# Two-layer hybrid attention and expert step: seven block products for the grouped-query projection of the sample tiles

**Trace summary.** The page is one execution under the profiler, slowest core; times in us unless marked ns, Lnnn a source line. Parts: engine busy times, 40 slices in busy tenths (PEclk is TensorE's granted clock), DMA queues, the critical chain, the costliest instruction groups (busy, mean ns, idle before and its releaser), DMA issues.

```text
span 1919.3 us, 21443 instructions
## 1 busy us (share of the span) xinstructions
PE 1767.5 (92%) x8548; PEld 973.8 (51%) x8548; DVE 673.2 (35%) x1377; ACT 325.9 (17%) x811; POOL 320.7 (17%) x349
## 2 busy tenths in 40 slices
PE   6999999999999998879889999999999999898887
PEld 2656877885533332323255587778844333332222
DVE  1135556742521222212122455567423222221112
ACT  2232223220310010000032322222112100010001
POOL 0216455330000000000002447533200000000000
PEclk9999999999899999989999999999999999999999
DMA  9236132139599999999961642312548999999997
GB/s 383 88 137 239 67 132 78 67 141 413 216 379 429 428 428 429 428 428 430 424 238 67 244 153 90 121 62 114 219 164 345 406 430 428 428 429 427 429 429 294
DMA packets 59585, 541.14 MB, mean 282 GB/s; under 512 B 7192, under 2 KB 7640, under 8 KB 14560
## 3 DMA queue, kind: packets, MB, share of 16 engines
q1 hardware_dynamic: 57952, 535.65, 67.8%
q0 software_dynamic: 1536, 4.13, 0.6%
HBM read 536.54 MB, written 3.21 MB: 281 GB/s over the span
## 4 chain that ended last, share of the span: by engine, by line
PE 75%; DMA 14%; DVE 4%; SPq 3%; ACT 2%; issue 1%; DVEq 0%; ACTq 0%
PE banks L2301 23%; PE banks L1866 10%; PE banks L1828 8%; DMA ring<-in_w_exp 8%; PE banks L1918 7%; DMA arena<-in_w_exp 4%; PE banks L2222 4%; PE banks L1720 4%; PE banks L1890 4%; SPq L677 3%; PE banks L2384 3%; PE banks L2091 1%; DMA ring<-in_w_att 1%; PE banks L1775 1%; PE banks L2032 1%
## 5 line engine op out<-in xcount | busy, mean ns | idle before, releaser
L2301 PE MATMUL banks<-arena 128*64 128x512 f32 x1616 | 365.7, 596 | 23.7 <-ACT arena L1145 12.1
L2301 PE MATMUL banks<-ring,arena 128*64 128x512 f32 x1456 | 336.1, 606 | 28.0 <-DMA ring<-in_w_exp 18.1
L2301 PEld LDWEIGHTS banks<-arena 128*64 128x64 f32 x1616 | 112.8, 137 | 255.0 <-issue 211.2
L2301 PEld LDWEIGHTS banks<-ring,arena 128*64 128x64 f32 x1456 | 102.8, 139 | 240.9 <-issue 191.5
L1657 DVE TENSOR_TENSOR arena<-banks,arena 32x512 f32<-32x512 f32 (+1 forms) x128 | 87.9, 687 | 276.0 <-PE banks L2301 274.7
L1828 PE MATMUL banks<-ring,arena 128*128 128x384 f32 (+1 forms) x512 | 161.7, 476 | 1.8 <-ACT arena L929 1.8
L1720 PE MATMUL banks<-arena 128*128 128x128 f32 (+3 forms) x740 | 107.1, 280 | 36.4 <-DVE arena L1642 18.5
L1720 PEld LDWEIGHTS banks<-arena 128*128 128x128 f32 (+3 forms) x740 | 83.1, 140 | 100.9 <-issue 41.9
L1828 PEld LDWEIGHTS banks<-ring,arena 128*128 128x128 f32 x512 | 97.2, 192 | 61.7 <-issue 2.7
L1918 PE MATMUL banks<-arena,ring 128*128 128x384 f32 x384 | 126.8, 488 | 0.0
L1137 ACT ACTIVATE arena<-banks 128x512 f32<-128x512 f32 x32 | 19.1, 597 | 515.8 <-PE banks L2301 515.8
(11 more groups left out here) (251 smaller groups left out, 2052.3 us busy)
## 6 DMA issues: line engine op xcount, KB each, us to landing
ring<-in_w_exp SPq DMA_DIRECT2D x75, 2048.0 KB, 29.1
arena<-in_w_exp SPq DMA_DIRECT2D x54, 2048.0 KB, 28.2
arena<-in_w_exp SPq DMA_DIRECT2D x94, 1024.0 KB, 26.7
ring<-in_w_att SPq DMA_DIRECT2D x80, 1024.0 KB, 7.0
ring<-in_w_exp SPq DMA_DIRECT2D x32, 1024.0 KB, 10.2
ring<-in_w_att SPq DMA_DIRECT2D x26, 768.0 KB, 8.3
arena<-in_w_att SPq DMA_DIRECT2D x12, 1024.0 KB, 10.9
ring<-in_w_att SPq DMA_DIRECT2D x8, 672.0 KB, 22.4
```

Of the source, the lines that this page charges most:

```text
L2301: ins = pe.matmul(PS[64 * h:64 * h + 64, bank], lhs(k), slots[i][:, c0:c0 + BF], start=k == 0, stop=k == KC - 1)
```

**Starting point.**

- median of 3 runs: 1918.81 us (1918.07 to 1920.51)
- profiled execution, its own time: 1921.14 us
- span of that execution: 1919.3 us
- TensorE busy (matmuls): 1767.5 us, 92%
- VectorE, ScalarE, GpSimd busy: 673.2, 325.9, 320.7 us
- mean granted TensorE clock: 0.982
- DMA: 541.14 MB, mean 282 GB/s

**Computes.**

```python
h = rmsnorm(x, p['norm1']) * (1.0 + scale1) + shift1
z = h @ p['w_in']
(c_q, c_kv, k_pe, gq, gk, gv, dq, dk, dv, g_mla, g_gqa, g_diff) = jnp.split(z, splits, axis=-1)
...
gq = rmsnorm(gq.reshape(b, t, GQA_HEADS, GQA_DIM), p['gqa_q_norm'])
gk = rmsnorm(gk.reshape(b, t, GQA_KV_HEADS, GQA_DIM), p['gqa_k_norm'])
```

**Patch.** The sample tiles of the grouped-query projection are computed by seven block products for eight (`two` with `GROUPED`): filling 0 holds the first 384 columns of both tiles, filling 1 the second, 28 matmuls of 128x192 each. GpSimd makes the token sums (`tile_sums(l, 1)`) at the head of the layer, the weight sums of the first half (`grouped_sums(l, 0)`) after the rotation of the latent key, those of the second (`grouped_sums(l, 1)`) after the rotation of the queries, step by step as the products of the first half have read the tiles. VectorE takes five of seven products out of PSUM and ScalarE two, where ScalarE took out all. In fillings with no value product ahead of them (0, 1, 3, 5, 7) banks 4 and 5 come one place later in the order, and the transposes of the second modulation block are put on bank 4.

```diff
 FILL = [[] for _ in range(NJ + 1)]
-for _t in range(1, NT):
-    FILL[_t - 1] += [("c1", _t, h) for h in range(2)]
...
+GROUPED = 2
+for _q in range(2):
+    FILL[_q] += [("two", GROUPED, _q, m) for m in PRODUCTS]
...
         if left and left == len(FILL[i]):
-            latest[4], latest[5] = n - 1.6, n - (1.7 if i == 7 else 1.5)
+            late = 0 if i and values_of(i - 1) else 1
+            latest[4], latest[5] = n - 1.6 + late, n - 1.5 + late
             holder.pop(4, None), holder.pop(5, None)
-        b = min((4, 5, 6, 7) if left > 2 else (6, 7), key=lambda x: latest[x])
+        b = 4 if user == ("adat", 1) else min((4, 5, 6, 7) if left > 2 else (6, 7), key=lambda x: latest[x])
...
-        TS = (SUMS[0][0], SUMS[0][1], at(25568, 4, P), SUMS[0][2])
+        TS = [(SUMS[0][0], SUMS[0][1], at(25568, 4, P), SUMS[0][2]),
+              (at(23264, 4, P), at(23776, 4, P), at(24288, 4, P), SUMS[0][2])]
+        WG = tuple(at(3072 + 4 * HALF * n, 4, HALF) for n in range(4))
...
-            def tile_sums(l):
-
-                pool.wait_ge(user_mm.s, user_mm.at(l, USER_AT["gate", 0, 3, M4] + 1))
+            def tile_sums(l, early):
+
+                if early:
+                    pool.wait_ge(ht_act.s, ht_act.at(l, 4 * NT))
+                    pool.wait_ge(ht_dve.s, ht_dve.at(l, 4 * NT))
+                    pool.wait_ge(mod_t.s, mod_t.at(l, 1))
+                else:
+                    pool.wait_ge(user_mm.s, user_mm.at(l, USER_AT["gate", 0, 3, M4] + 1))
...
+            def grouped_sums(l, q):
+
+
+                units = [place[l, ("c1", u)] for u in range(4)]
+                for i, first, load, _ in units:
+                    pool.wait_ge(filled[first].s, 16 * load)
+                b11, b12 = ([columns(units[u][0], q, h) for u in range(2)] for h in range(2))
+                b21, b22 = ([columns(units[u][0], q, h) for u in range(2, 4)] for h in range(2))
+                t1, t2, t3, t4 = ([t[:, 0:2], t[:, 2:4]] for t in WG)
+                if q == 0:
+                    pool.wait_ge(sq2_ok.s, sq2_ok.at(l, 1))
+                else:
+                    pool.wait_ge(user_mm.s, user_mm.at(l, USER_AT["two", GROUPED, 0, M5] + 1))
+                pool.tensor_tensor(t1[0], b12[0], b11[0], ALU.subtract)
+                link(pool.tensor_tensor(t1[1], b12[1], b11[1], ALU.subtract), l)
+                if q:
+                    pool.wait_ge(user_mm.s, user_mm.at(l, USER_AT["two", GROUPED, 0, M6] + 1))
+                pool.tensor_tensor(t2[0], b22[0], t1[0], ALU.subtract)
+                link(pool.tensor_tensor(t2[1], b22[1], t1[1], ALU.subtract), l)
+                if q:
+                    pool.wait_ge(user_mm.s, user_mm.at(l, USER_AT["two", GROUPED, 0, M4] + 1))
+                for u in range(2):
+                    pool.tensor_tensor(t3[u], b22[u], b12[u], ALU.subtract)
+                pool.tensor_tensor(t4[0], b21[0], t2[0], ALU.subtract)
+                pool.tensor_tensor(t4[1], b21[1], t2[1], ALU.subtract).then_inc(two_ok.s, 1)
...
                 elif gate_count(b, u) == 1:
-                    pool.wait_ge(mod_t.s, mod_t.at(l, 1))
+                    pool.wait_ge(user_mm.s, user_mm.at(l, USER_AT["two", GROUPED, 1, M4] + 1))
...
+                tile_sums(l, 1)
                 pool.wait_ge(user_act.s, user_act.at(l, evacuated(USER_AT["c0", 2, 1])))
...
+                grouped_sums(l, 0)
...
+                grouped_sums(l, 1)
                 pool.wait_ge(rg_ok.s, rg_ok.at(l, 1))
...
                     if i == 1:
 
-                        act.wait_ge(user_act.s, user_act.at(l, evacuated(USER_AT["c1", 2, 1])))
+                        act.wait_ge(user_act.s, user_act.at(l, evacuated(USER_AT["c1", 0, 1])))
+                        act.wait_ge(user_dve.s, user_dve.at(l, evacuated(USER_AT["two", GROUPED, 1, M4])))
                         nc.scalar.activation(SQG, ZG[:, :, 0:640], ACT.Square).then_inc(sqg_ok.s, 1)
```

More of the change, by code:

```diff
@@ L399, in packed_vectors @@
     return out
-DVE_LINKS = 139
-POOL_LINKS = 58
+DVE_LINKS = 143
+POOL_LINKS = 64
 def backbone(nc, a):
@@ L599, in backbone @@
         sums_ok, gate_ok, tokens_ok = sem("sums_ok", 11), sem("gate_ok", 11), sem("tokens_ok", 3)
-        tiles_ok, two_ok = sem("tiles_ok", 1), sem("two_ok", 4)
+        tiles_ok, two_ok = sem("tiles_ok", 2), sem("two_ok", 6)
         rows_out, gain_out, g1_in, g2_in = sem("rows_out", 32), sem("gain_out", 64), sem("g1_in", 16), sem("g2_in", 64)
@@ L730, in rotate @@
                 return pool.tensor_tensor(z, t1, t2, ALU.add)
-            def tile_sums(l):
-                pool.wait_ge(user_mm.s, user_mm.at(l, USER_AT["gate", 0, 3, M4] + 1))
+            def tile_sums(l, early):
[5 more added lines that the diff above has]
+                    pool.wait_ge(user_mm.s, user_mm.at(l, USER_AT["gate", 0, 3, M4] + 1))
                 a11, a12, a21, a22 = hT[:, 0:4, P:2 * P], hT[:, 4:8, P:2 * P], hT[:, 0:4, 2 * P:TOK], hT[:, 4:8, 2 * P:TOK]
-                s1, s2, s3, s4 = TS
+                s1, s2, s3, s4 = TS[early]
                 link(pool.tensor_tensor(s1, a21, a22, ALU.add), l)
@@ L854, in _ @@
                 weight_sums(l, 0, 3)
-                tile_sums(l)
+                tile_sums(l, 0)
                 for f in range(2):
@@ L1332, in product @@
                 if key[0] == "two":
-                    c = 768 * b + TOK * u
-                    first, second = ZD[:, 1, c:c + TOK], ZD[:, 2, c:c + TOK]
+                    c, z = (TOK * u, ZG) if b == GROUPED else (768 * b + TOK * u, ZD)
+                    first, second = z[:, 1, c:c + TOK], z[:, 2, c:c + TOK]
                 else:
@@ L1876, in two @@
                 ps = user_bank(l, key)
-                units = [arrived(l, "c2", 4 * f + u) for u in range(4)]
+                early = int(f == GROUPED)
+                units = [arrived(l, "c1", u) if early else arrived(l, "c2", 4 * f + u) for u in range(4)]
                 if m == M5:
-                    pe.wait_ge(tiles_ok.s, tiles_ok.at(l, 1))
-                    pe.wait_ge(two_ok.s, two_ok.at(l, 2 * f + q + 1))
+                    pe.wait_ge(tiles_ok.s, tiles_ok.at(l, 2 - early))
+                    pe.wait_ge(two_ok.s, two_ok.at(l, q + 1 if early else 2 * f + q + 3))
                 a11, a12, a22 = hT[:, 0:4, P:2 * P], hT[:, 4:8, P:2 * P], hT[:, 4:8, 2 * P:TOK]
@@ L1883, in two @@
                                  for u, h in ((0, 0), (2, 0), (2, 1)))
-                t1, t2, t3, t4 = ([t[:, k] for k in range(4)] for t in WT[q])
-                s1, s2, s3, s4 = TS
+                t1, t2, t3, t4 = ([t[:, k] for k in range(4)] for t in (WG if early else WT[q]))
+                s1, s2, s3, s4 = TS[early]
                 lhs, rhs = {M5: (s1, t1), M1: (a11, b11), M2: (a12, b21), M6: (s2, t2), M3: (s4, b22), M7: (s3, t3),
@@ L1940, in fill @@
                 if kind == "c1":
-                    project(l, key, [("c1", u) for u in range(4)], ZG_W, 384, 384 * key[2], key[1],
-                            key[1:] == (2, 1))
+                    project(l, key, [("c1", u) for u in range(4)], ZG_W, 384, 384 * key[2], 0, False)
                 elif kind == "c2":
```

**Effect.** Run time stayed within half a per cent, down by 0.34%.

| | before | changed |
|---|---|---|
| median | 1918.81 us (20 runs, 1911.33 to 1921.63) | 1912.46 us (20 runs, 1902.74 to 1915.86) |
| ratio | | 0.9966, 95% interval 0.9955 to 0.9977 |
| span of the profiled execution | 1919.3 us | 1910.8 us |
| VectorE, GpSimd busy | 673.2, 320.7 us | 691.4, 362.0 us |

What follows compares the result with a forecast made beforehand. The prediction took TensorE, almost without a gap, to bound each layer's attention stage, with the expert weights behind moving along. Its terms, 4.9 + 1.3 + 1.0 - 0.4 = 6.8 us, gave 1912.0 us, range 1908.5 to 1916.5.

Steps and rivals of the forecast that it cites:

- Four fillings at 1.23 us each, 4.9 us: Grouped-query projection in two layers: seven block products for eight ordinary ones take 4 x 1.23 = 4.9 us off TensorE.
- 0.4 us charged for GpSimd's weight sums that barely fit: Second-half sums, 4.1 us on GpSimd, must fit the 4.3 us between fillings 0 and 1; 0.2 us charged per layer.
- 1.3 us in layer 1 for the modulation matmuls, nothing in layer 0: Modulation matmuls no longer wait 1.28 us for ScalarE's copy; a weight transfer takes the gain in layer 0 only.
- 1 us for banks 4 and 5 coming later in fillings 5 and 7: Fillings 5 and 7: the later start on banks 4 and 5 gives 1 us over both layers, a loose estimate.
- The way to the other side, 1920 us by VectorE slowed beside GpSimd: GpSimd's sums slow VectorE's normalisation, softmax and evacuations by some 2 us at four places TensorE waits for: about 1920 us.

Runs made afterwards that it cites:

- the two later traces: The changed kernel run again twice without an edit, each time beside the kernel before: 1908.44 us, ratio 0.9949, and 1909.87 us, ratio 0.9958.

**Why the prediction was right, and where its terms were off.**

**The main cause.** The forecast was a gain of 6.8 us, to 1912.0 us. The change made the kernel 6.5 us faster (1918.81 to 1912.46 us by the medians, ratio 0.9966, interval 0.9955 to 0.9977). Where TensorE's clock holds, the part of both layers between the latent transposes and the differential projection is 8.2 to 8.3 us shorter in two traces of the changed kernel. Seven block products for eight in the two fillings of the grouped-query projection (a filling is the list of matmuls TensorE works at during one job's softmax), 9.10 and 9.18 us for 10.32 and 10.34 us, are 2 x (1.22 + 1.16) = 4.8 us of it. Most of the rest is the new order of banks in the later fillings, where PSUM banks 4 and 5, which the preparation of the next job uses too, come one place later: the changed kernel with this order in fillings 0 and 1 alone gained 5.3 us there, 2.8 us less than the changed kernel in the trace beside it. TensorE is the path there, and everything behind, the transfers of expert weights too, moved along: in the first trace the lead of 4.90 us at the differential projection of layer 0 was still 4.85 us at the latent transposes of layer 1. In the two later traces it grew there from 5.3 to 11.2 us and from 5.6 to 7.1 us; nothing was lost behind, and executions differ by several us in work that the change leaves alone.

**Four fillings at 1.23 us each, 4.9 us: right in size, on a condition that was not named.** With the products alone and the old order of banks, filling 0 took about 10.3 us, as long as the ordinary products, and filling 1 9.55 us: the third product waited for ScalarE's copy out of bank 5. With banks 4 and 5 one place later in these two fillings alone they took 9.10 and 9.18 us, the two stretches together were 5.3 us shorter than before, and the kernel took 1912.86 us, ratio 0.9966. The prediction counted the order of banks as an extra for other fillings; in the traces the products themselves need it, and a filling now asks for a bank seven times where it asked twice. The times of the two kernels, 1913.36 and 1912.86 us, lie too close to show it: the products with the old order were already 5.3 us faster than the kernel before, while their one trace, of the slowest execution, shows 1.7 us.

**0.4 us charged for GpSimd's weight sums that barely fit: it was nothing.** GpSimd ended its last sum at 113.80 us, filling 1 began at 113.95 us. The reserve is 0.15 us, so "barely" was right and the charge was not needed.

**1.3 us in layer 1 for the modulation matmuls, nothing in layer 0: this step missed, both ways.** The prediction had these matmuls freed of a 1.28 us wait for ScalarE's copy, with a weight transfer taking the gain in layer 0 alone. The wait for the copy did go in both. In layer 1 the last weight transfer then ended a wait of 1.13 us (at 1101.04 us), and from the start of filling 3 to the end of filling 4 only 0.04 us was gained, in the two later traces 0.1 and 0.2 us. In layer 0, where nothing was counted, 0.6 us was kept. The premise that a transfer seen in layer 0 would not appear in layer 1 came from a trace in which the bank's wait had hidden it.

**1 us for banks 4 and 5 coming later in fillings 5 and 7: mis-sized, 2.6 us in the traces.** Filling 5 went from 9.8 to 9.10 us in each layer, filling 7's wait from 1.43 us for ScalarE to 0.84 us for VectorE, 1.3 us per layer. Two traces without a fall of the clock bear it out: the changed kernel gained 2.8 us over the one with the new order in fillings 0 and 1 alone. The times alone do not prove this part: those two took 1909.87 and 1912.86 us with overlapping intervals, and the new order of banks put into the kernel before gave 1918.69 us for 1918.71 us, ratio 0.9997 (0.9984 to 1.0009), and its one trace had three falls of the clock in these stretches.

**What the sum left out: the clock.** In the first trace of the changed kernel the granted clock stood at 0.50, 1.2 GHz, for some 3.4 us, through the first product of filling 0 in both layers, 1.7 us lost in each, so that the two layers gained 4.8 us and not 8.2 us. It was absent in two further traces of the same kernel, and present in both layers with the bank order alone, where the filling held the ordinary products. So neither the products nor the kernel fixes it: it differs from one execution to the next. Whether the changed kernel meets it more often than the kernel before is not shown. That 1912.46 us lies so near the 1912.0 us forecast is luck in part: the terms were too low by about 1.4 us in all (6.8 us against 8.2 us where the clock holds), and low clock in part of the executions, which was not counted, may stand against that; this is an inference. On the two later occasions the gain was 9.8 and 8.1 us by the ratios. The Trainium skill, "TensorE: Matmul & The Clock Gate", section "What's actually happening", says of a kernel's start that the number of matmuls at the low clock differs between runs of one and the same kernel. The three traces of one program show such a difference in the middle of a kernel: two falls in these stretches in one, none in the others.

**The way to the other side, 1920 us by VectorE slowed beside GpSimd: the mechanism was there and cost nothing.** It had the new sums slow VectorE at four places that TensorE would wait for. The three scalings in filling 0 took 2.53 us beside the sums, as against 0.94 us alone, but their result is wanted only when the filling ends, some 5 us later. The latent normalisation ended at 67.3 us, 5 us ahead of the transposes that read it. The Trainium skill, "GPSIMD Engine Reference", in its table at the head, has the SBUF interfaces shared between GpSimd and VectorE, with contention for VectorE instructions in a 2-port mode or with two inputs from SBUF. The 2.53 us fit that if the scaling ran in such a mode, which the trace does not name. The 2.81 us from which the prediction argued stood beside GpSimd's scaling and rotation of the grouped-query tokens, not beside sums; the slowing came with the sums all the same.

**What to carry to other kernels.**

Count a saving on TensorE together with the banks it asks for: seven short groups for two long ones turn over PSUM faster, and with the first of them on banks that another engine still holds, the whole gain of filling 0 went into waits in the trace. Work that is free to go anywhere belongs first on banks that no one else is reading. When a wait is taken away, look for the one it hid, in each layer by itself: the 1.28 us for a copy gave 0.6 us in one layer and 0.04 to 0.2 us in the other.

**What the hardware showed.**

The clock can fall to its lower level right inside a busy stage: TensorE had stood idle for 1.57 us (95.37 to 96.94 us), had worked again for over 1 us at 1.00, and then ran at 0.50 from 98.5 to 101.9 us. With the same 1.57 us of idleness ahead, other executions kept 1.00. A fall costs 1.7 us here, a quarter of the 6.5 us gained, and two falls in a trace of a change like this can be taken for a fault of the change. Filling the gap with two unread matmuls gave 1911.11 us against 1908.44 us, no gain; what sets off the fall is not shown.

Beside GpSimd's sums VectorE's three scalings (two of 128x384, one of 128x128 values) took 2.7 times as long, 2.53 us for 0.94 us, while the sums themselves nearly kept their pace, 1.00 to 1.11 us each.
